# Stick-breaking attention: two interleaved chains of head pairs in place of one

**Trace summary.** How to read it: one execution, slowest core, us unless ns; L and a number is a source line. 1 busy time by engine, 2 the same in 40 slices (tenths; PEclk the granted TensorE clock), 3 DMA queues, 4 the chain that set the end, 5 groups by cost and what they waited for, 6 DMA issues and landing times.

```text
span 9966.1 us, 106429 instructions; the slowest of 8 cores (9907.0 to 9966.1 us)
## 1 busy us (share of the span) xinstructions
PE 6507.6 (65%) x30016; PEld 2499.8 (25%) x30016; DVE 4918.1 (49%) x5838; ACT 5598.0 (56%) x7002; POOL 1671.9 (17%) x3254
## 2 busy tenths in 40 slices
PE   5777444444659999787555555555555555488894
PEld 2333222222223334332111111111111111133331
DVE  3666776776536556422434344333434343166663
ACT  3555222222315445335888888978888885055553
POOL 2222333332021111121000000000000000221110
PEclk8999666666877778898989898989888898799997
DMA  5222111111980110321000000000000002811114
GB/s 121 81 81 73 55 48 46 43 48 38 297 207 31 47 51 30 93 99 62 3 16 2 16 2 16 2 16 14 4 15 3 3 3 69 192 40 45 51 43 150
DMA packets 302653, 562.58 MB, mean 56 GB/s; under 512 B 95104, under 2 KB 109568, under 8 KB 299904
## 3 DMA queue, kind: packets, MB, share of 16 engines
q0 software_dynamic: 98256, 272.43, 9.5%
q1 hardware_dynamic: 203824, 283.35, 9.5%
HBM read 399.18 MB, written 214.43 MB: 62 GB/s over the span
## 4 chain that ended last, share of the span: by engine, by line
PE 31%; issue 20%; ACT 19%; DVE 18%; DMA 10%; DVEq 1%; ACTq 0%; SPq 0%; POOL 0%; POOLq 0%
ACT at_ez L1130 8%; PE f_x L493 7%; PE f_o L465 5%; ACT at_pm L1156 5%; DVE f_scr L506 5%; DVE mi_acc L624 3%; PE mi_x L578 3%; DVE at_att L1160 2%; DVE sd_adl L784 2%; DMA mo_hres<-xT 2%; ACT at_sp L1139 2%; PE aq_x L1041 2%; PE at_x L1146 2%; PE at_op L1169 2%; DMA f_wup<-ffn_up_w 2%
## 5 line engine op out<-in xcount | busy, mean ns | idle before, releaser
L1160 DVE TENSOR_TENSOR at_att<-at_ez,at_pm 128x1024 bf16<-128x1024 f32 (+3 forms) x1152 | 1310.0, 1137 | 2173.0 <-ACT at_pm L1156 2160.6
L1139 ACT ACTIVATE at_sp<-at_ez,vecs_sb 128x1024 bf16<-128x1024 f32 (+3 forms) x1152 | 1240.3, 1077 | 487.6 <-DVE at_ez L1133 399.9
L1146 PE MATMUL at_x<-at_sp,cb_sb 128*128 128x512 bf16 x2304 | 761.8, 415 | 1143.2 <-ACT at_pm L1156 1142.5
L493 PE MATMUL f_x<-f_u,f_wup 128*128 128x512 bf16 x5632 | 1367.8, 406 | 178.6 <-ACT f_scr L501 144.4
L506 DVE SCALAR_TENSOR_TENSOR f_scr<-f_scr,vecs_sb 128x512 f32<-128x512 f32 x1408 | 1038.4, 750 | 321.3 <-POOL f_scr L497 196.7
L1130 ACT ACTIVATE at_ez<-at_z 128x1024 f32<-128x1024 f32 (+3 forms) x1152 | 1087.2, 944 | 75.8 <-PE at_z L1124 75.5
L1156 ACT ACTIVATE at_pm<-at_x 128x1024 f32<-128x1024 f32 (+3 forms) x1152 | 1074.9, 933 | 5.9 <-PE at_x L1151 5.8
L493 PEld LDWEIGHTS f_x<-f_u,f_wup 128*128 128x128 bf16 x5632 | 570.7, 103 | 974.0 <-issue 631.7
L465 PE MATMUL f_o<-f_g,f_wdn 128*128 128x512 bf16 x2816 | 710.8, 419 | 134.9 <-DVE f_hout L472 101.7
L1169 PE MATMUL at_op<-at_att,at_V 128*64 128x512 bf16 x2304 | 510.2, 428 | 430.5 <-DVE at_att L1160 382.5
L499 ACT COPY f_scr<-f_x 128x512 f32<-128x512 f32 x704 | 408.2, 580 | 571.2 <-PE f_x L493 571.1
(11 more groups left out here) (158 smaller groups left out, 9022.4 us busy)
## 6 DMA issues: line engine op xcount, KB each, us to landing
zsT<-mi_zo POOLq DMA_DIRECT2D x128, 256.0 KB, 2.5
yT<-sd_yo POOLq DMA_DIRECT2D x32, 1024.0 KB, 7.9
mo_y<-yT SPq DMA_DIRECT2D x32, 1024.0 KB, 10.3
mo_z<-zsT SPq DMA_DIRECT2D x32, 1024.0 KB, 13.4
f_h<-hA SPq DMA_DIRECT2D x16, 2048.0 KB, 9.0
f_hres<-hA SPq DMA_DIRECT2D x128, 256.0 KB, 2.9
hB<-f_hout POOLq DMA_DIRECT2D x128, 256.0 KB, 3.0
f_wup<-ffn_up_w POOLq DMA_DIRECT2D x80, 256.0 KB, 14.2
```

What stands on the lines that cost most here:

```text
L493: P.op("pe", lambda e, k=k, c=c, s=s: e.matmul(ps_x[s][:], lhsT=wup[:, k, c * 128:(c + 1) * 128], rhs=u[:, k, :], start=(k == 0), stop=(k ...
L1139: P.op("act", lambda e: e.activation(out=sp[rs][:, :, c0:], in_=ez[r][:, :, c0:], func=AF.Ln, bias=self.vcol("one")), reads=[b_ez[r], self ...
L1146: P.op("pe", lambda e, hd=hd: e.matmul(xps[:, hd, :], lhsT=TGE, rhs=sp[rs][:, hd, :], start=first, stop=first, skip_group_check=True), rea ...
L1160: P.op("dve", lambda e: e.tensor_tensor(out=att[ra][:, :, c0:], in0=ez[r][:, :, c0:], in1=pm[pi_][:, :, c0:], op=ALU.mult), reads=[b_ez[r] ...
```

**Timings so far.**

| what | value |
|---|---|
| time, median of 2 runs | 9974.1 us (9971.59 to 9976.61) |
| time of the profiled execution | 9967.59 us |
| span of its slowest core | 9966.1 us |
| TensorE busy | 6507.6 us (65%) |
| ScalarE (ACT) busy | 5598.0 us (56%) |
| VectorE (DVE) busy | 4918.1 us (49%) |
| GpSimd (POOL) busy | 1671.9 us (17%) |
| ScalarE busy, 7000 to 8000 us of the span | 850.76 us |
| TensorE busy, same stretch | 586.64 us, granted clock 0.90 |
| VectorE busy, same stretch | 400.59 us |

**Task.**

```python
def stick_breaking_attention(q, k, v):
    bsz, s, h, d = q.shape
    nblk = s // SB_BLOCK
    scale = 1.0 / math.sqrt(d)
    qb = q.reshape(bsz, nblk, SB_BLOCK, h, d).transpose(1, 0, 3, 2, 4)
    kt = k.transpose(0, 2, 1, 3).astype(jnp.float32)
    vt = v.transpose(0, 2, 1, 3).astype(jnp.float32)
    starts = jnp.arange(nblk, dtype=jnp.int32) * SB_BLOCK
    kpos = jnp.arange(s, dtype=jnp.int32)

    def block(args):
        qblk, i0 = args
        qpos = i0 + jnp.arange(SB_BLOCK, dtype=jnp.int32)
        mask = kpos[None, :] < qpos[:, None]
        zl = jnp.einsum('bhqd,bhkd->bhqk', qblk.astype(jnp.float32), kt) * scale
        log_1m = jnp.where(mask, -jax.nn.softplus(zl), 0.0)
        later = lax.cumsum(log_1m, axis=3, reverse=True) - log_1m
        att = jnp.where(mask, jnp.exp(jax.nn.log_sigmoid(zl) + later), 0.0)
        return jnp.einsum('bhqk,bhkd->bhqd', att, vt)

    o = lax.map(block, (qb, starts))
    return o.transpose(1, 0, 3, 2, 4).reshape(bsz, s, h * d).astype(q.dtype)
```

**Patch.** The 8 pairs are dealt out to two chains (`ch`), pair `p = 2r + ch`, and the program issues stages 1, 2 and 3 of chain 0 and then those of chain 1, for each i. Within a chain stage 2 now follows one step behind stage 1 and stage 3 two steps behind. Each chain has its own K, Q and V buffers (two each), its own running sum `x` and output accumulator in PSUM, and its own rings in SBUF (`ez` 3, `sp` 3, `pm` 2, `att` 3). The logits have one PSUM buffer in place of two, which the chains share. The instructions of a step are the same as before, with the same shapes.

```diff
@@ -1070,120 +1070,131 @@
         nc, P, T = self.nc, self.P, self.T
         NQG = T // TT
         NKB = T // 128
+        NCH = 2
+        NR = AH // 2 // NCH
         self.oT = self.dram("oT", [D, T], BF16)
         bd = {n: self.dbuf(n) for n in ("KT", "QT", "V_tm", "oT")}
         with ExitStack() as st:
             sb = lambda n, s, d: st.enter_context(nc.sbuf_tensor(f"at_{n}", s, d))
             ring = lambda n, s, d, k: [sb(f"{n}{i}", s, d) for i in range(k)]
             bufs = lambda n, k: [Buf(f"{n}{i}") for i in range(k)]
-            KTp = ring("KT", [128, T], BF16, 2); b_KT = bufs("KT", 2)
-            QTp = ring("QT", [128, T], BF16, 2); b_QT = bufs("QT", 2)
-            Vp = ring("V", [128, NKB, 128], BF16, 2); b_V = bufs("V", 2)
-            NE, NS_, NA = 4, 5, 3
-            ez = ring("ez", [128, 2, TT], F32, NE); b_ez = bufs("ez", NE)
-            sp = ring("sp", [128, 2, TT], BF16, NS_); b_sp = bufs("sp", NS_)
-            pm = ring("pm", [128, 2, TT], F32, 2); b_pm = bufs("pm", 2)
-            att = ring("att", [128, 2, TT], BF16, NA); b_att = bufs("att", NA)
-            osb = ring("o", [128, TT], BF16, 2); b_osb = bufs("o", 2)
+            NE, NS_, NA = 3, 3, 3
+            C = []
+            for ch in range(NCH):
+                c_ = {}
+                c_["KT"] = ring(f"KT{ch}_", [128, T], BF16, 2); c_["bKT"] = bufs("KT", 2)
+                c_["QT"] = ring(f"QT{ch}_", [128, T], BF16, 2); c_["bQT"] = bufs("QT", 2)
+                c_["V"] = ring(f"V{ch}_", [128, NKB, 128], BF16, 2); c_["bV"] = bufs("V", 2)
+                c_["ez"] = ring(f"ez{ch}_", [128, 2, TT], F32, NE); c_["bez"] = bufs("ez", NE)
+                c_["sp"] = ring(f"sp{ch}_", [128, 2, TT], BF16, NS_); c_["bsp"] = bufs("sp", NS_)
+                c_["pm"] = ring(f"pm{ch}_", [128, 2, TT], F32, 2); c_["bpm"] = bufs("pm", 2)
+                c_["att"] = ring(f"att{ch}_", [128, 2, TT], BF16, NA); c_["batt"] = bufs("att", NA)
+                c_["osb"] = sb(f"o{ch}", [128, TT], BF16); c_["bosb"] = Buf("osb")
+                c_["xps"] = st.enter_context(nc.psum_tensor(f"at_x{ch}", [128, 2, TT], F32)); c_["bx"] = Buf("x", True)
+                c_["ops"] = st.enter_context(nc.psum_tensor(f"at_op{ch}", [128, TT], F32)); c_["bo"] = Buf("op", True)
+                C.append(c_)
             msk = sb("msk", [128, 4, TT], F32); b_msk = Buf("msk")
             P.op("sp", lambda e: e.dma_start(out=msk[:].rearrange("p a b -> p (a b)"), in_=self.consts_d[:, NCB * 128:NCONST * 128]),
                  writes=[b_msk], dma=True)
-            pst = lambda n, s: st.enter_context(nc.psum_tensor(f"at_{n}", s, F32))
-            zps = [pst(f"z{i}", [128, 2, TT]) for i in range(2)]; b_z = [Buf(f"z{i}", True) for i in range(2)]
-            xps = pst("x", [128, 2, TT]); b_x = Buf("x", True)
-            ops = [pst(f"op{i}", [128, TT]) for i in range(2)]; b_o = [Buf(f"op{i}", True) for i in range(2)]
+            zps = st.enter_context(nc.psum_tensor("at_z", [128, 2, TT], F32)); b_z = Buf("z", True)
             TGE, TLT = self.cb[:, 4, :], self.cb[:, 5, :]
 
-            def load_pair(p):
-                i = p % 2
-                P.op("sp", lambda e: e.dma_start(out=KTp[i][:], in_=self.KT[p * 128:(p + 1) * 128, :]),
-                     reads=[bd["KT"]], writes=[b_KT[i]], dma=True)
-                P.op("sp", lambda e: e.dma_start(out=QTp[i][:], in_=self.QT[p * 128:(p + 1) * 128, :]),
-                     reads=[bd["QT"]], writes=[b_QT[i]], dma=True)
+            def load_pair(ch, r):
+                c_, i, p = C[ch], r % 2, r * NCH + ch
+                P.op("sp", lambda e: e.dma_start(out=c_["KT"][i][:], in_=self.KT[p * 128:(p + 1) * 128, :]),
+                     reads=[bd["KT"]], writes=[c_["bKT"][i]], dma=True)
+                P.op("sp", lambda e: e.dma_start(out=c_["QT"][i][:], in_=self.QT[p * 128:(p + 1) * 128, :]),
+                     reads=[bd["QT"]], writes=[c_["bQT"][i]], dma=True)
                 P.op("sp", lambda e: e.dma_start(
-                    out=Vp[i][:], in_=self.V_tm[:, p * 128:(p + 1) * 128].rearrange("(b p) d -> p b d", p=128)),
-                    reads=[bd["V_tm"]], writes=[b_V[i]], dma=True)
+                    out=c_["V"][i][:], in_=self.V_tm[:, p * 128:(p + 1) * 128].rearrange("(b p) d -> p b d", p=128)),
+                    reads=[bd["V_tm"]], writes=[c_["bV"][i]], dma=True)
 
             steps = []
-            for p in range(AH // 2):
+            for r in range(NR):
                 for qg in range(NQG):
                     kbs = list(range(qg * 4 + 3, -1, -1))
                     for n, kb in enumerate(kbs):
-                        steps.append((p, qg, kb, n == 0, n == len(kbs) - 1))
-
-            def stage1(si):
-                p, qg, kb, first, last = steps[si]
-                pi, r, z = p % 2, si % NE, si % 2
+                        steps.append((r, qg, kb, n == 0, n == len(kbs) - 1))
+
+            def stage1(ch, si):
+                c_ = C[ch]
+                r_, qg, kb, first, last = steps[si]
+                pi, r = r_ % 2, si % NE
                 if first and qg == 0:
-                    if p == 0:
-                        load_pair(0)
-                    if p + 1 < AH // 2:
-                        load_pair(p + 1)
+                    if r_ == 0:
+                        load_pair(ch, 0)
+                    if r_ + 1 < NR:
+                        load_pair(ch, r_ + 1)
+                KTp, QTp, ez, sp = c_["KT"][pi], c_["QT"][pi], c_["ez"], c_["sp"]
                 for hd in range(2):
                     rows = slice(hd * 64, (hd + 1) * 64)
                     P.op("pe", lambda e, hd=hd, rows=rows: e.matmul(
-                        zps[z][:, hd, :], lhsT=KTp[pi][rows, kb * 128:(kb + 1) * 128],
-                        rhs=QTp[pi][rows, qg * TT:(qg + 1) * TT], start=True, stop=True),
-                        reads=[b_KT[pi], b_QT[pi]], writes=[b_z[z]], inc=(hd == 1))
+                        zps[:, hd, :], lhsT=KTp[rows, kb * 128:(kb + 1) * 128],
+                        rhs=QTp[rows, qg * TT:(qg + 1) * TT], start=True, stop=True),
+                        reads=[c_["bKT"][pi], c_["bQT"][pi]], writes=[b_z], inc=(hd == 1))
                 j = kb - qg * 4
                 c0 = max(j, 0) * 128
-                P.op("act", lambda e: e.activation(out=ez[r][:, :, c0:], in_=zps[z][:, :, c0:], func=AF.Exp),
-                     reads=[b_z[z]], writes=[b_ez[r]])
+                P.op("act", lambda e: e.activation(out=ez[r][:, :, c0:], in_=zps[:, :, c0:], func=AF.Exp),
+                     reads=[b_z], writes=[c_["bez"][r]])
                 if j >= 0:
                     P.op("dve", lambda e: e.tensor_tensor(out=ez[r][:, :, c0:], in0=ez[r][:, :, c0:],
                                                           in1=msk[:, j, c0:].unsqueeze(1).to_broadcast([128, 2, TT - c0]), op=ALU.mult),
-                         reads=[b_ez[r], b_msk], writes=[b_ez[r]])
+                         reads=[c_["bez"][r], b_msk], writes=[c_["bez"][r]])
                 rs = si % NS_
                 if c0 > 0:
-                    P.op("pool", lambda e: e.memset(sp[rs][:, :, 0:c0], 0.0), writes=[b_sp[rs]])
+                    P.op("pool", lambda e: e.memset(sp[rs][:, :, 0:c0], 0.0), writes=[c_["bsp"][rs]])
                 P.op("act", lambda e: e.activation(out=sp[rs][:, :, c0:], in_=ez[r][:, :, c0:], func=AF.Ln, bias=self.vcol("one")),
-                     reads=[b_ez[r], self.b_const], writes=[b_sp[rs]["v"]])
-
-            def stage2(si):
-                p, qg, kb, first, last = steps[si]
+                     reads=[c_["bez"][r], self.b_const], writes=[c_["bsp"][rs]["v"]])
+
+            def stage2(ch, si):
+                c_ = C[ch]
+                r_, qg, kb, first, last = steps[si]
                 r, rs, rp, ra = si % NE, si % NS_, (si - 1) % NS_, si % NA
+                xps, sp, ez, pm, att = c_["xps"], c_["sp"], c_["ez"], c_["pm"], c_["att"]
                 for hd in range(2):
                     P.op("pe", lambda e, hd=hd: e.matmul(xps[:, hd, :], lhsT=TGE, rhs=sp[rs][:, hd, :],
                                                          start=first, stop=first, skip_group_check=True),
-                         reads=[b_sp[rs], self.b_const], writes=[b_x], inc=(first and hd == 1))
+                         reads=[c_["bsp"][rs], self.b_const], writes=[c_["bx"]], inc=(first and hd == 1))
                 if not first:
                     for hd in range(2):
                         P.op("pe", lambda e, hd=hd: e.matmul(xps[:, hd, :], lhsT=TLT, rhs=sp[rp][:, hd, :],
                                                              start=False, stop=True, skip_group_check=True),
-                             reads=[b_sp[rp], self.b_const], writes=[b_x], inc=(hd == 1))
+                             reads=[c_["bsp"][rp], self.b_const], writes=[c_["bx"]], inc=(hd == 1))
                 pi_ = si % 2
                 c0 = max(kb - qg * 4, 0) * 128
```

(42 more changed lines are left out.)

**Predicted.** The prediction took ScalarE to bound the attention phase, with only its idle time able to go. Its terms summed as 9974 - 50 - 13 + 20 = about 9930 us, range 9860 to 10010.

**Outcome.** Faster: a run takes 0.67% less time than it did.

The changed kernel takes 9900.44 us (median of 41 runs), the kernel before 9961.84 us (median of 40). The ratio is 0.9933 with a 95% interval of 0.9913 to 0.9953: 67 us less, 47 to 87 us by the interval; it is taken from the executions in the faster of the program's two states, so it is not quite the ratio of the two medians. The profiled execution took 9854.14 us, its slowest core 9852.6 us. That is 113 us under the span of before, and not all of it is the change: on these cores the attention phase also began earlier, at 4521 to 4543 us against 4555 to 4606 us, with the same code ahead of it and a mean granted clock of 0.867 against 0.850. A better measure is the attention stretch, from the start of the first exp of the logits to the start of the last output copy, both on ScalarE.

The account below looks back on a forecast made before the run.

Parts of the forecast that it names:

- the wait for the mask: Diagonal steps: a narrow product ahead of the mask on VectorE in three of eight, about 0.5 us each, 50 us less.
- the V loads: At a new pair, last output products wait for a V load: 45 us becomes 32, two places with two loads each.
- the start of the second chain: Chain 1's first steps wait behind more loads: about 20 us more, once.
- ScalarE bounds the phase: Attention phase: ScalarE's passes stay 3402 us busy, so at most the 569 us idle ahead of them can go.
- private running sums bring nothing: TensorE's wait for the read of `x` goes, but ScalarE loses only 5.9 us behind `x`, so nothing comes back.
- The shared logit buffer: Single logit buffer is free after one exp, 2 us before it is needed, so it costs little.
- The slow way that the forecast named: Shared logit buffer stalls ScalarE 0.2 us in each of 1152 steps: 230 us, giving 10160 us; slower had chance 0.05.

**Why the prediction was right.**

The forecast was 9930 us and no change beyond 2%: a sum of -50 us for the wait for the mask, -13 us for the V loads and +20 us for the start of the second chain. The measured ratio is 0.9933, 67 us less. The direction, a change of less than 2% and the main mechanism held; the sum was 24 us short, because it lacked some small terms that together made about 30 us. Below, the attention stretch is the time from the first exp of the logits to the last output copy, both on ScalarE: 3776.2 us before, 3703.7 us in the changed kernel.

1. That ScalarE bounds the phase, so that only its idle time can go, was right. Its passes are as long as before (1077, 945 and 933 ns on average, 1077, 944 and 933 before), and its idle time ahead of them fell from 569 to 512 us. In the traces ScalarE and VectorE keep their program order: in the kernel before a 0.42 us mask whose input was ready at 6014.17 us began at 6015.22 us, as the product ahead of it ended. The Trainium skill says as much, on the page "TensorE: Matmul & The Clock Gate", section "Architectural detail: the array is 16× 32×32, not 1× 128×128": the queues of ScalarE and VectorE are strictly first in, first out. The trace agrees.

2. The main cause of the gain is the shorter queue on VectorE ahead of the mask. On the four diagonal steps of a query group the ln pass waits for VectorE's mask, and VectorE takes the mask only after the product ahead of it in program order. In the changed kernel the diagonal steps of the two chains stand side by side, so three of eight masks that had a full product (1.23 us) ahead of them have a narrow one of the other chain (0.43 or 0.69 us). The 768-wide ln waits 1.21 us where it waited 1.72 us, and ScalarE's idle time ahead of all ln passes fell from 487.6 to 447.2 us, by 40 us, 29 of them on the 768-wide steps. With chain 1 started four steps later, so that the masks have full products of the other chain ahead again, that idle time rose to 503.9 us and the attention stretch from 3704 to 3735 us, although the waits for logits fell by 29 us in the same run.

   The forecast for this term was 50 us, three steps at about 0.5 us each in 32 pairs of query groups; it measured 40 us. What it did not have is GpSimd: on the second 512-wide step of a pair of groups the zeroing of `sp` now ends last, and the ln starts 0.48 us after the mask's end, not 0.15 us as on the steps around it. On 31 such steps that is about 10 us, an estimate from this one place. The 57 us that the shifted chains gave back are more than the 40 us, because the shift also puts a full product ahead of the 1024-wide mask, which had a 256-wide one in the kernel before.

   The product's 1226 ns also fits the Trainium skill: the page "VectorE: DVE Perf Modes", section "The TRN2 errata — SBUF-src ops pay a fixed extra latency per instruction", gives (N + 151)/0.96 ns for an fp32 add of two tensors, which for 1024 elements would be 1224 ns, an estimate, as the product here is no add and writes bf16.

3. That private running sums bring nothing was nearly right. With the two sums declared as one buffer again TensorE idled 1564 us behind ScalarE's read, and the stretch grew by 11 us, from 3703.7 to 3714.5 us. The step "ScalarE loses only 5.9 us behind `x`, so nothing comes back there" put this term at nothing. About 4 us of it fall in the last pair of query groups, where ScalarE waits twice for 2.16 us for the sum; the rest comes in steps of 0 to 0.3 us over the phase.

4. The V loads at new pairs were forecast to fall from 45 to 32 us. Before, six waits for logits there made 42 us (6.6 to 7.6 us each); now they are 11 to 12 us at each of two places, 24 us in all. The direction was right and the gain 18 us, not 13: two loads together cost 12 us, not 16.

5. The start was right: 20 us was forecast for chain 1's first load, and its first exp waited 21.8 us. The forecast names no row for the 20 us, so that it came so close is luck in part.

6. The shared logit buffer was forecast to cost little. It cost ScalarE nothing: all six waits for logits in the changed kernel stand at the start or at a V load. TensorE does wait for it, 1544 us, while ScalarE is busy with an ln and an exp of the other chain. The slow way that the forecast named, 0.2 us in each of 1152 steps, did not happen.

7. What the sum did not have: the kernel before also waited 19 us for logits in short waits of 0.30 or 0.36 us, 17 of them ahead of full-width exps, mostly right after the diagonal steps; these waits are gone. One of them:

```profile
6049.67 1.01 PE L1146 MATMUL at_x<-at_sp,cb_sb 128*128 128x512 bf16 x2 [1.48 <-ACT at_pm L1156]
...
6052.03 0.61 PE L1124 MATMUL at_z<-at_QT,at_KT 64*128 64x512 bf16 x2
...
6052.80 1.02 ACT L1130 ACTIVATE at_ez<-at_z 128x1024 f32<-128x1024 f32 x1 [0.36 <-PE at_z L1124]
```

TensorE had stood 1.48 us behind ScalarE's read of the running sum, and then worked without a gap through the sums and the output product to the logits. The granted clock from 6049 to 6053 us was 0.50, the lower of its two levels (1.2 GHz), and two sum products took 1.01 us, against 0.59 us from 5980 to 5984 us, where the clock was 1.00. With one running sum for both chains in the changed kernel these waits did not come back, so the single sum alone does not make them; what in the new order removes them was not tested and stays open.

The sum by rows, on the slowest core of each: ln -40, waits for logits other than the first -15 (V loads -18, start +22, short ones -19), waits for the running sum -5, together -61 of 69 us. The rest is about 8 us. In full steps the two kinds of exp start about 0.1 us before the pass ahead of them ends (1.00 us long, the next one 0.91 us later), and one that waited does not. Their waits inside the stretch fell from 69 to 8 in number, so some 6 us of the rest could be overlap won back; that is an estimate and was not measured by itself. The Trainium skill has the overlap of back-to-back passes at about 93 ns (page "ScalarE: Activation LUTs", section "What ACT_TABLE_LOAD costs"); the trace agrees with the size.

**What to carry to other kernels.**

When one engine is the bound, a second independent chain helps it only where it shortens a wait of that engine. Here ScalarE was already pipelined over steps, so putting 1564 us of TensorE idle time back behind a single accumulator cost 11 us, and most of the gain came from which instruction stands ahead of the mask in VectorE's queue. Before interleaving, list the waits of the bounding engine and ask of each what will stand ahead of its releaser in the new program order. A wait with several releasers is booked to the last one: judge a change by the idle time of the waiting group, not by the row of one releaser.

**What the runs showed that was not expected.**

- 116 us less wait booked to the mask brought 40 us, because on 62 of 256 diagonal steps the wait is now booked to GpSimd. On 29 of them only the booking moved: the zeroing that is named there writes `att`, which the ln pass does not read, and at the one looked at the ln starts 0.15 us after the mask's end, as on the steps around it. On 31 second 512-wide steps the zeroing of `sp`, which stands behind the issue of the output store, does end last. Without the mask that zeroing held ScalarE for 69 us in the changed kernel and 2 us in the kernel before.
- Taking the mask out shortened the attention stretch by 330 us in the kernel before (3776.2 to 3446.2 us), not by the 400 us booked to it: other waits took its place, 26 us of them for the running sum.
- TensorE idled 1.0 to 1.6 ms of the attention stretch in every version, behind the running sum or behind the logit buffer (1143 us behind the sum before, 1544 us behind the buffer in the changed kernel). Which of the two hardly mattered: with one running sum for both chains the wait moved from the buffer to the sum, 1564 us, and the stretch grew by 11 us.
